# The opening of a norm: order of mean, weight splits and modulation tiles

## What was changed

In each closing, the mean of an output group is taken ahead of that group's gate product (`token_mean`, also at the end of the kernel), behind a wait for the sum of squares. The third half tile of the next section (half 2) is no longer split by ScalarE at the end of `closing` and by VectorE in `norm_scale`, but by both in the norm's loop (`h0` is 2 on both). In that loop ScalarE splits a half tile behind the rounding of the pair, and no longer ahead of it. TensorE runs five modulation tiles ahead of the transposes and none directly behind them, where it ran four and two; the order of the sections is changed to match.

```diff
-    ("ff1_0", "ff1_0", "MAAAAMAAMAMAM" + layout(64, FF1_ADA, FF1_DIRECT)[5:]),
+    ("ff1_0", "ff1_0", "MAAAAAMAMAMAM" + layout(64, FF1_ADA, FF1_DIRECT)[5:]),
...
-    ("rec_in_a", "rec_in_a", "MAAAAMAAMAMAM" + "AM" * 8 + "MMM"),
+    ("rec_in_a", "rec_in_a", "MAAAAAMAMAMAM" + "AM" * 8 + "MMM"),
...
-    ("ff1_1", "ff1_1", "MAAAAMAAMAMAM" + layout(64, (), LAST_DIRECT)[5:]),
+    ("ff1_1", "ff1_1", "MAAAAAMAMAMAM" + layout(64, (), LAST_DIRECT)[5:]),
...
             def opening(n, section):
-                norm_fill(section, 0, TILE)
+                norm_fill(section, 0, TILE + 1)
                 if n == 3:
                     pe.wait_ge(state_rows_ready, 1)
                 turn_normed(n, 0, 3)
-                norm_fill(section, TILE, TILE + 2)
...
                 squares_of_x(n, 1)
-                split_early(ahead, 2, 4)
...
             def norm(n, ahead, h0):
                 for j in range(KC // 2):
-                    if j >= h0:
-                        split_early(ahead, j, j + 1)
                     act.wait_ge(mod_ready, n * KC // 2 + j + 1)
                     nc.scalar.activation(xt[:, 2 * j:2 * j + 2, 0:NG * T],
                                          h_mod[:, j % 2].rearrange("p c g t -> p c (g t)"), ACT.Copy).then_inc(mod_hi, 1)
+                    if j >= h0:
+                        split_early(ahead, j, j + 1)
...
-            norm(1, "ff1_0", 4)
+            norm(1, "ff1_0", 2)
...
                 out_done.add(T4.m)
+                dve.wait_ge(out_read_act, ACT_READS[T4.sum] + g + 1)
+                mean_of(ssq, slice(g, g + 1))
                 dve.wait_ge(ada_fin, gate_of(T4))
                 token_out(T4, g)
-                mean_of(ssq, slice(g, g + 1))
...
-                norm_scale(n, ahead, 2)
-                norm(n, gain, ahead, 3)
+                norm_scale(n)
+                norm(n, gain, ahead, 2)
...
-            def norm_scale(n, ahead, h):
+            def norm_scale(n):
                 dve.wait_ge(ssq_ready, 4 * (n + 1))
                 mean_of(ssq_x, slice(0, NG))
-                if ahead:
-                    split_early(ahead, h, h + 1)
                 dve.wait_ge(rstd_ready, NORM_RSTD(n))
```

More of the change, by code:

```diff
@@ L1306, in _ @@
             closing("ff2_0", 2, "rec_in_a")
-            norm(2, "rec_in_a", 4)
+            norm(2, "rec_in_a", 2)
             section("rec_in_a")
@@ L1323, in _ @@
             closing("rec_out", 3, "ff1_1")
-            norm(3, "ff1_1", 4)
+            norm(3, "ff1_1", 2)
             section("ff1_1")
@@ L1815, in _ @@
             ada_rows_out(0)
-            norm_scale(0, None, 0)
+            norm_scale(0)
             ada_store(0)
```

## The computation

```python
m  = silu(cond) @ w_ada + b_ada                 # shift, scale, gate, for both groups of tokens
h  = rmsnorm(y, g_pre) * (1 + scale) + shift    # the norm in front of a sub-layer
o  = sublayer(h)                                # att_out, ff2, rec_out: the last product of each
y  = y + gate * rmsnorm(o, g_post)              # gated residual
```

## Where the time went without the edit

| what | value |
|---|---|
| median of 3 runs | 2423.45 us (2421.76 to 2426.95) |
| span of the profiled execution | 2419.6 us |
| TensorE (PE) busy | 2332.6 us, 96% |
| VectorE (DVE) busy | 1514.9 us, 63% |
| ScalarE (ACT) busy | 1054.8 us, 44% |
| DMA engines, mean rate | 245 GB/s |
| chain that ended last | PE 86%, DVE 5%, DMA 4%, ACT 2% |
| PE, DVE, ACT busy in 1290 to 1325 us | 31.92, 26.97, 14.20 of 35.00 us, granted clock 0.90 |
| remainder of one pair in the norm (L1567, DVE) | 0.68 us |
| transposes in the norm (L869, PE) | 192 in 2419.6 us, idle ahead of them 23.1 us for DVE's diagonal (L1553) |

### Profiler output for the unedited kernel

The page is one execution under the profiler, slowest core; times in us unless marked ns, Lnnn a source line. Parts: engine busy times, 40 slices in busy tenths (PEclk is TensorE's granted clock), DMA queues, the critical chain, the costliest instruction groups (busy, mean ns, idle before and its releaser), DMA issues.

```text
span 2419.6 us, 30515 instructions
## 1 busy us (share of the span) xinstructions
PE 2332.6 (96%) x12167; PEld 1826.3 (75%) x12167; DVE 1514.9 (63%) x2090; ACT 1054.8 (44%) x1404; POOL 82.1 (3%) x139
## 2 busy tenths in 40 slices
PE   6999999999999999999999999899999999999997
PEld 2766666678888887777776777677888888888886
DVE  3455754477677755555446757776877765555555
ACT  2432343344343444444434357744444444445443
POOL 2000000000000000000000011000000000000000
PEclk9999999999999999999999999999999999999999
DMA  8899887877777667777786977646767656555652
GB/s 306 305 335 334 314 318 270 313 262 259 247 278 250 238 196 262 262 261 256 260 291 216 326 247 248 209 163 215 269 221 239 197 178 193 193 191 183 208 192 105
DMA packets 306110, 593.21 MB, mean 245 GB/s; under 512 B 21008, under 2 KB 21264, under 8 KB 305712
## 3 DMA queue, kind: packets, MB, share of 16 engines
q1 hardware_dynamic: 300016, 576.91, 69.4%
q0 software_dynamic: 5952, 14.36, 1.9%
HBM read 587.76 MB, written 3.42 MB: 244 GB/s over the span
## 4 chain that ended last, share of the span: by engine, by line
PE 86%; DVE 5%; DMA 4%; ACT 2%; issue 1%; SPq 1%; POOL 0%; DVEq 0%; ACTq 0%; POOLq 0%
PE bank L725 23%; PE bank L715 15%; PE bank L717 14%; PE bank L716 14%; PE bank L727 11%; PE bank L662 5%; DVE w_lo L1350 2%; DMA raw<-in_w_ada 2%; PE bank L869 1%; PE bank L700 1%; DMA raw<-in_w_att_in 1%; DMA bias_rows<-in_b_ada 1%; ACT w_hi L1046 1%; PE bank L742 1%; DMA raw<-in_w_att_out 1%
## 5 line engine op out<-in xcount | busy, mean ns | idle before, releaser
L1350 DVE TENSOR_TENSOR w_lo<-raw,w_hi 128x1024 fp32r<-128x1024 f32 x712 | 864.0, 1222 | 415.1 <-ACT w_hi L1046 411.3
L1046 ACT ACTIVATE w_hi<-raw 128x1024 fp32r<-128x1024 f32 x712 | 744.0, 1055 | 780.2 <-PE bank L727 323.0
L725 PE MATMUL bank<-xt,w_hi 128*128 128x512 f32 x2560 | 915.3, 402 | 11.0 <-DVE w_lo L1350 9.6
L727 PE MATMUL bank<-xt,w_lo 128*128 128x256 f32 x2560 | 719.0, 281 | 0.0
L715 PE MATMUL bank<-w_hi,xt 128*128 128x512 f32 x1568 | 623.2, 397 | 19.1 <-DVE w_lo L1350 17.1
L716 PE MATMUL bank<-w_lo,xt 128*128 128x512 f32 x1568 | 612.7, 391 | 0.0
L717 PE MATMUL bank<-w_hi,xt 128*128 128x512 f32 x1568 | 612.6, 391 | 0.0
L725 PEld LDWEIGHTS bank<-xt,w_hi 128*128 128x128 f32 x2560 | 482.9, 189 | 158.3 <-issue 25.9
L727 PEld LDWEIGHTS bank<-xt,w_lo 128*128 128x128 f32 x2560 | 485.7, 190 | 0.5
L715 PEld LDWEIGHTS bank<-w_hi,xt 128*128 128x128 f32 x1568 | 295.2, 188 | 142.3 <-issue 50.1
L717 PEld LDWEIGHTS bank<-w_hi,xt 128*128 128x128 f32 x1568 | 295.2, 188 | 62.9
(11 more groups left out here) (192 smaller groups left out, 942.4 us busy)
## 6 DMA issues: line engine op xcount, KB each, us to landing
raw<-in_w_ff SPq DMA_DIRECT2D x512, 512.0 KB, 4.7
raw<-in_w_ada SPq DMA_DIRECT2D x344, 512.0 KB, 6.8
raw<-in_w_att_in SPq DMA_DIRECT2D x72, 512.0 KB, 5.4
raw<-in_w_rec_in SPq DMA_DIRECT2D x64, 512.0 KB, 6.1
R<-in_w_ada SPq DMA_DIRECT2D x80, 256.0 KB, 5.5
raw<-in_w_att_out SPq DMA_DIRECT2D x32, 512.0 KB, 6.4
raw<-in_w_rec_out SPq DMA_DIRECT2D x32, 512.0 KB, 4.3
gain_rows<-in_g_post_mix POOLq DMA_DIRECT2D x8, 256.0 KB, 5.0
```

The lines of the kernel that those rows point to most:

```text
L725: nc.tensor.matmul(ps[m][:, :], w_hi[:, h, k, m * P:(m + 1) * P], xt[:, c, :], start=(begin and k == 0), stop=False)
L727: mm = nc.tensor.matmul(ps[m][:, 0:NG * T], w_lo[:, h, k, m * P:(m + 1) * P], xt[:, c, 0:NG * T], start=False, stop=(end and k == 1))
L1046: nc.scalar.activation(w_hi[:, n % NSPLIT, :, :], raw[:, T4.p % NRAW, 2 * q:2 * q + 2, :], ACT.Copy)\
L1350: V.tensor_tensor(w_lo[:, n % NSPLIT, :, :], raw[:, T4.p % NRAW, 2 * q:2 * q + 2, :], w_hi[:, n % NSPLIT, :, :].bitcast(fp32), ALU.subtrac ...
```

## On the chip

Run time stayed within half a per cent, up by 0.29%.

The kernel with the change takes 2429.45 us in the median of ten runs (2423.4 to 2433.88), against 2421.67 us for the kernel before in ten runs (2418.31 to 2426.95). The ratio is 1.0029 with a 95% interval of 1.0019 to 1.0038: slower by 7.0 us (4.6 to 9.2 us), worked out from the ratio and 2421.67. The profiled execution took 2428.87 us, with a span of 2427.1 us where the one before had 2419.6 us.

The account below looks back on a forecast made before the run. The prediction took TensorE (96% busy) to bound the kernel, with VectorE pacing the openings' loop. Three openings add +0.6 to +4.2 us and the tail gives back about 0.5: 2425.3 us, range 2419.0 to 2431.0.

Parts of the forecast that it names:

- slow case: At the openings: fifth modulation tile lands late, transposes start no earlier, clock still falls; 2.4 us per opening, 2430.2 us.
- serial chain: In the norm's loop: scaling 1.37, rounding 0.63, high part 1.06, low part 1.23 us follow serially, say 4.25 us a step.
- gains at the front: In each opening: a shorter chain to the diagonal starts TensorE's transposes earlier, up to 1.4 us, counted as 1.0.
- waiting for GpSimd: In the second opening: VectorE waited 0.51 us for GpSimd's root, which the earlier mean can hide.
- the third split: In the second opening: it holds VectorE until 1292.64, while the root of the norm is done at 1291.59.
- the clock would stay up: In the openings: if filling the gap keeps the granted clock up, 5.9 becomes about 4.7 us; last tile 0.2 us later.
- how much later the last tile of the first block starts: In each opening: VectorE's pace makes that tile 1.4 us later, or 0.2 us if the clock stays up.
- +0.6 to +4.2 us for three openings: Over the three openings: the time added by the later last tile, +0.6 to +4.2 us.
- a gain of 0.5 us: At the kernel's tail: taking the mean ahead of its product gives back about 0.5 us.
- the modulation tiles' new places cost the time: In the openings, an experiments' rival: five tiles ahead and none behind cost more than they fill; ratio 1.003, no chance given.
- ScalarE's order costs by itself: In the norm's loop, an experiment's rival: about 2.5 us in every opening, ratio 1.003, no chance given.

## Afterwards

### Why the prediction was right in direction and low in size

The forecast was 2425.3 us, a loss of about 2 us, with a range up to 2431.0 and most of the chance on a difference within 0.2%. The measured time, 2429.45 us against 2421.67, lies in the range; the loss, 7.0 us (4.6 to 9.2), is above 0.2%, an outcome to which the forecast gave a chance of 0.23. The forecast's own slow case, 2430.2 us, comes near the measured time by luck. In that case the fifth modulation tile landed late and the clock fell in the transposes. The tile did land late in the second opening, but the clock did not fall there.

**The main cause, forecast rightly.** In the norm's loop ScalarE now makes the high part of a weight half (its rounded copy, `w_hi`) behind the rounding of the pair, and VectorE waits for it, to make the low part, before its next pair. The forecast had this serial chain at 4.25 us a step; it measured 4.15 us, with 1.05 us of VectorE's waiting in each of six steps, against about 3.7 us for TensorE's own step. VectorE thus sets the pace, and TensorE waits 3.0 to 3.2 us ahead of the last tile of the next section's first block, where it never waited before. That this is what costs is shown by two runs that cut the chain at different links and left all else of the change: with ScalarE's split ahead of the rounding again the kernel took 2412.31 us, ratio 0.9956 (0.9943 to 0.9968) to the kernel before, and with VectorE's split one step later 2416.34 us, ratio 0.9968 (0.9955 to 0.998). The whole change stands at 1.0029. By the difference of the ratios the order costs about 0.73% of the time, some 18 us, and it turns a gain of 0.44% into a loss of 0.29%.

**The gains at the front, forecast about rightly.** An opening is the stretch in which TensorE takes up the next section, first with modulation tiles, then with the transposes of `x`; there are three. The start of the transposes was put 1.0 us earlier per opening; it came 1.53, 0.34 and 1.33 us earlier, counted from the opening's first modulation tile. (The two delays that the forecast saw removed, 0.51 us of waiting for GpSimd and 1.05 us of the third split, add up to about 1.6 us, where it wrote up to 1.4.) The forecast left it open whether the clock would stay up once the gap ahead of the transposes was filled. It did: the granted clock over the transposes was 1.00 in all three openings, where it was 0.50, 0.50 and 0.67, and the scaling of pair two came 4.62 us behind their start, where the forecast had 4.7 for that case and the kernel before 5.5 to 5.9.

**The step that was mis-sized.** The sum counted how much later the last tile of the first block starts, 0.2 to 1.4 us per opening, and took that tile's own time as unchanged. The chain came out as counted: the tile starts 30.5 us behind the transposes' start in all three openings, where the forecast's terms for a clock that stays up give 30.9 (4.7 + 6 x 4.25 + 0.7). From the first modulation tile, its start moved by -1.06, +0.41 and +0.68 us, which sums to nothing. The loss in the openings came behind it.

TensorE waits 3.03 to 3.15 us for VectorE's last remainder just ahead of that tile, and in two openings of the three the granted clock over it fell from 1.00 to 0.65 and 0.77: from its start to the reading of its last bank, the tile took 8.62 and 7.45 us in place of 5.95 and 5.96. With the second opening's 0.12 us gained, that is +4.04 us, and the three openings, each counted from its first modulation tile up to that reading, are 4.07 us longer together. That the forecast's +0.6 to +4.2 us for three openings holds this number is luck, since another term moved than the one that it counted. The forecast had the wait in its own numbers (VectorE paces, TensorE is ahead) and saw that filling a wait saves the clock; it did not ask what a new wait, put in front of that tile's 5.95 us of products, would do to it.

The rest of the difference between the two profiles, 3.4 us, lies outside the openings, where the forecast counted a gain of 0.5 us. The larger part of what its sum was short of lies there, and the cause of that part is open.

**The rivals.** That the modulation tiles' new places cost the time falls: with five ahead and none behind the kernel reached 2412.31 us, and with four ahead and two behind, and the rest of the change kept, its three openings summed to 140.08 us, against 139.86 with the whole change and 135.79 before. That ScalarE's order costs by itself falls too: alone in the kernel before, where it makes a chain of four steps and not six, it measured 2422.62 us, ratio 0.9997 (0.9986 to 1.0008). The loss needs the order together with a TensorE that comes to the last tile before the chain has ended; whether the two further steps or TensorE's earlier start bring that about wasn't separated.

**What stays open.** Of the 7.5 us between the two profiled spans, 3.4 lie outside the openings, most of it (2.4 us) between the end of the second opening and the start of the third. That stretch took 339.4 us before and 341.7 after. In the other four profiles, one for each kernel, it varied between 338.3 and 342.6 us, and the stretch ahead of the first opening, over all six, between 479.1 and 481.3. The 3.4 us are of the size of that spread. But the two kernels that have the chain and whose TensorE waits for it are the two longest in the later stretch, so an effect of the change isn't ruled out; it wasn't traced. The forecast's gain of 0.5 us at the end of the kernel wasn't isolated either: from the end of the third opening on, the kernel took 706.74 us, and 707.08 us before. And no run separates how the gain at the front divides among the earlier mean, the moved halves and the fifth tile.

### What to carry to other kernels

When two engines hand work back and forth in a loop, write down for one step who waits for whom: moving an instruction behind another on one engine can lengthen the step of the other although neither does more work. Work made ahead of the wait (here the high part, for whose input ScalarE never waited in this loop) left VectorE's step at 3.0 us; made behind it, it became a link of a chain of 4.15 us. And a sum that ends with "TensorE waits about 3 us here" isn't finished: ask which products stand right behind the wait, and what they cost if the clock falls there.

### What the runs showed of the hardware that was not expected

A TensorE wait ahead of the same tile had two outcomes, and its length didn't sort them. With the change, waits of 3.03, 3.15 and 3.14 us in one execution were followed by a granted clock of 0.65, 1.00 and 0.77 over the tile, which took 8.62, 5.83 and 7.45 us. With the modulation tiles alone put back to four ahead and two behind, waits of 2.80, 2.08 and 1.83 us were followed by 1.00, 0.77 and 0.77, and by 5.92, 7.44 and 7.40 us: the two shorter waits lost clock and the longest did not. What decides it no run here shows. With the chain cut, the granted clock was 1.00 in all three openings.

The dip cost about as much in one place as in the other. In the kernel before, TensorE waited 4.22 to 4.35 us ahead of the transposes and the lower level fell into them: 24 of them took 5.49, 5.49 and 4.28 us. At the upper level they would take about 2.9 us (an estimate: 24/32 of the 3.91 us that 32 of them took with the change), so the dip cost some 2.6, 2.6 and 1.3 us there, against 2.67 and 1.49 us in the last tile.

GpSimd's root of one column took 1.54 us in the second opening of the kernel before, where it started beside a residual of VectorE with both tensors in SBUF (the on-chip memory of the tiles), and 0.55 us after, beside a product that reads PSUM (the memory that TensorE writes). The other two openings show 1.54 and 1.55 us before and 0.55 us after. The rows of before, and then the product of after:

```profile
1284.97 1.28 DVE L1529 SCALAR_TENSOR_TENSOR x<-gate,small,x 128x1024 f32<-128x1024 f32 x1
1285.12 1.54 POOL L560 TENSOR_TENSOR small<-small 128x1 f32<-128x1 f32 x1 [4.88 <-DVE small L1513]
```

```profile
1287.36 0.69 DVE L1373 TENSOR_TENSOR gate<-bank,gate 128x512 f32<-128x512 f32 x1
```

The Trainium skill says in "SBUF — State Buffer", section "SBUF: two separate sides", that a VectorE operation with two SBUF inputs and a GpSimd operation that reads SBUF exclude each other, and whichever starts first holds the port to its end; the trace agrees, since the slow root ends at 1286.66 us, behind the residual's end at 1286.25 us.
